# The issue order and depth of the first row gathers in a hybrid attention layer with expert retrieval

**Trace summary.** The page is one execution under the profiler, slowest core; times in us unless marked ns, Lnnn a source line. Parts: engine busy times, 40 slices in busy tenths (PEclk is TensorE's granted clock), DMA queues, the critical chain, the costliest instruction groups (busy, mean ns, idle before and its releaser), DMA issues. The chain is left out here.

```text
span 399.9 us, 4442 instructions; the slowest of 8 cores (395.6 to 399.9 us)
## 1 busy us (share of the span) xinstructions
PE 300.6 (75%) x1607; PEld 114.4 (29%) x1607; DVE 185.5 (46%) x518; ACT 72.0 (18%) x196; POOL 74.5 (19%) x93
## 2 busy tenths in 40 slices
PE   4979699999999774547482476788969577666675
PEld 1435364346333211213232322323312122111001
DVE  2280333430000501381879789999989545430001
ACT  1320222112001100002012341333124222120000
POOL 2000200000001200000042225323337523332000
PEclk9989788887788785665577555555589955556556
DMA  8999999999999999999879999999999999999993
GB/s 215 308 325 342 341 344 328 341 343 337 332 347 336 347 338 337 338 343 347 312 230 311 343 335 331 343 340 334 338 343 338 324 323 337 337 341 334 343 328 115
DMA packets 16750, 129.67 MB, mean 324 GB/s; under 512 B 2518, under 2 KB 3158, under 8 KB 5594
## 3 DMA queue, kind: packets, MB, share of 16 engines
q1 hardware_dynamic: 7352, 66.48, 49.5%
q0 software_dynamic: 9376, 62.90, 46.6%
HBM read 133.32 MB, written 0.26 MB: 334 GB/s over the span
## 5 line engine op out<-in xcount | busy, mean ns | idle before, releaser
L761 DVE CUSTOM_DVE_ANT_0 sq<-ring,psum 128x1024 f32<-128x1024 f32 x64 | 75.5, 1216 | 26.2 <-DMA ring<-in_peer_u,idx 24.8
L1096 PE MATMUL psum<-xt,ht 96*128 96x512 bf16 x128 | 58.3, 564 | 21.1 <-DVE dot L761 19.1
L1168 PE MATMUL psum<-ring,ht 128*32 128x512 f32 x248 | 51.6, 918 | 15.4 <-DMA ring<-in_peer_v,idx_v 15.1
L397 POOL DMA_INDIRECT ring<-in_peer_u,idx x32 | 30.2, 943 | 110.1 <-PE psum L847 67.4
L394 POOL DMA_INDIRECT ring<-in_peer_v,idx_v x31 | 30.8, 994 | 54.4 <-DVE dot L761 26.4
L988 PE MATMUL psum<-ring,ht 128*128 128x512 f32 x64 | 39.3, 746 | 0.0
L847 PE MATMUL psum<-ring,xt 128*32 128x256 f32 x256 | 25.1, 558 | 15.1 <-DMA ring<-in_w_pq 15.1
L1096 PEld LDWEIGHTS psum<-xt,ht 96*128 96x128 bf16 x128 | 9.4, 112 | 68.4 <-DVE dot L761 59.5
L873 PE MATMUL psum<-ring,ht 128*128 128x320 f32 x64 | 25.1, 521 | 0.0
L847 PE MATMUL psum<-ring,mixt 128*32 128x512 f32 x128 | 20.2, 780 | 5.7 <-DMA ring<-in_w_out 5.7
L501 ACT ACTIVATE dot_act<-dot 128x1 f32<-128x1 f32 x32 | 9.4, 294 | 77.2 <-DVE dot L761 77.1
(11 more groups left out here) (234 smaller groups left out, 298.3 us busy)
## 6 DMA issues: line engine op xcount, KB each, us to landing
ring<-in_w_z SPq DMA_DIRECT2D x8, 2048.0 KB, 33.1
ring<-in_w_out SPq DMA_DIRECT2D x8, 2048.0 KB, 18.5
ring<-in_w_pq SPq DMA_DIRECT2D x7, 2048.0 KB, 37.6
ring<-in_w_lat SPq DMA_DIRECT2D x8, 832.0 KB, 18.5
ring<-in_w_uq SPq DMA_DIRECT2D x4, 768.0 KB, 26.1
xt<-in_xt SPq DMA_DIRECT2D x4, 512.0 KB, 11.5
ring<-in_w_ukv SPq DMA_DIRECT2D x2, 1024.0 KB, 26.1
ring<-in_w_pq SPq DMA_DIRECT2D x2, 1024.0 KB, 37.7
```

What stands on the lines that cost most here:

```text
L397: G.indirect_dma_start(ring[:, (G0 + g) % SLOTS, :], None, d["peer_u"], bass.IndirectOffsetOnAxis(idx[:, half, pair:pair + 1], 0)).then_in ...
L761: V.tensor_tensor_reduce(junk[:, cs], ring[:, use % SLOTS, cs], psum[:, 4 + 2 * a:6 + 2 * a, :].rearrange("p b n -> p (b n)"), 1.0, 0.0, A ...
L1096: ins = MM(bank[4 + j], pick_row[0:PARTS * T, n % PAIRS].rearrange("p a n -> p (a n)"), x_rows[0:PARTS * T, QC * j:QC * (j + 1)], start=Tr ...
L1168: ins = MM(psum[T * j:T * (j + 1), 2, :], coefs[:, n, :], w[:, :, j, :], start=n == 0, stop=n == TILES - 2)
```

**Starting point.**

| | before |
|---|---|
| time, median of 3 runs (lowest to highest) | 402.29 us (401.01 to 402.46) |
| the profiled execution's own time | 401.8 us |
| its span, slowest core (all 8 cores) | 399.9 us (395.6 to 399.9) |
| TensorE / VectorE / ScalarE / GpSimd busy | 75% / 46% / 18% / 19% |
| DMA | 129.67 MB, mean 324 GB/s |
| DMA share of the chain of waits | 9% (one gather of `peer_v`, 36.05 us) |

**Task.**

```python
def peer_ffn(x, w_q, subkeys, u_tab, v_tab):      # the last part of the layer
    ...
        q = (xblk @ w_q).reshape(t, PEER_HEADS, 2, PEER_D_HALF)
        s = jnp.einsum('thpd,hpnd->thpn', q, subkeys).astype(jnp.float32)
        sv, si = lax.top_k(s, PEER_TOPK)
        ...
        experts = jnp.take_along_axis(cand_id, top_pos, axis=-1)
        g = jax.nn.softmax(top_s, axis=-1).astype(xblk.dtype)
        u = u_tab[experts]
        a = jax.nn.gelu(jnp.einsum('thkd,td->thk', u, xblk))
        vv = v_tab[experts]
        return jnp.einsum('thk,thkd->td', g * a, vv)

def reference(x, ...):
    h = rmsnorm(x)
    proj = h @ w_in
    ...                                            # gMLP group and latent attention
    x = x + concat(out_a, out_b) @ w_out
    return x + peer_ffn(rmsnorm(x), peer_w_q, peer_subkeys, peer_u, peer_v)
```

**Modification.** The number of places between a gather and the one whose landing it awaits goes from three to four. Gathers 0 and 1 no longer wait for any landing, gathers 2 and 3 wait for the last pair of query tiles, gathers 4 and 5 for the two single ones, and gathers 6 to 14 for the gather four places ahead. Order, sizes, slots and the waits for indices and free slots stay.

```diff
-IN_FLIGHT = 3
+IN_FLIGHT = 4
...
                 pool.wait_ge(*freed(G0 + g - SLOTS))
-                if g < 2:
+                if g in (2, 3):
                     pool.wait_ge(*landed(G0 - 4))
-                elif g < 4:
-                    pool.wait_ge(last_in[g - 2], 16)
-                elif g < LAG:
+                elif g in (4, 5):
+                    pool.wait_ge(last_in[g - 4], 16)
+                elif 5 < g < LAG:
                     pool.wait_ge(*landed(G0 + g - IN_FLIGHT))
```

**Predicted.** The prediction took the DMA engines to bound the kernel. From 402.29 us it subtracted 0.7 us for the first gather's earlier start and nothing for the deeper look-ahead, giving about 401.6 us, range 399.6 to 403.0.

**Outcome.** New time over old: 0.9955, so close to no change.

| | before | after |
|---|---|---|
| time, median of 22 runs each (lowest to highest) | 402.46 us (401.01 to 404.3) | 400.61 us (398.8 to 402.84) |
| ratio after / before, 95% interval | | 0.9955 [0.9941, 0.9969] |
| the profiled execution's own time | 401.8 us | 399.98 us |
| its span, slowest core (all 8 cores) | 399.9 us (395.6 to 399.9) | 398.2 us (395.8 to 398.2) |

The kernel became 1.8 us faster (0.45%; 95% interval 0.31% to 0.59%). The order of instructions on each engine is the same in both kernels; only the waits in front of the first gathers differ.

The account below looks back on a forecast made before the run.

Parts of the forecast that it names:

- the DMA engines' idle time and the bytes: Whole kernel: the DMA engines bound it; what counts is the bytes, which stay, and moments when the engines have nothing to move.
- the first gather's wait for a landing: Hand-over from query tiles to gathers: without this wait the first gather could start 0.9 us sooner; 0.7 us taken.
- the rest of the gap: Hand-over gap of 3.6 us beyond the first gather's wait: the indices come late, so it stays.
- the deeper look-ahead: Four gathers ahead should give nothing: with three in flight the engines are already busy 1.00 of 216 to 245 us.
- The strongest way to the other side: Early gathers share engines with the last query tiles; second half's retrieval is late by a microsecond or two; about 403.5 us.

**Why the prediction was right in its direction and too small.**

**The main cause.** The change makes the kernel 1.8 us faster because it takes 1.9 us of idle time from the DMA engines where the stream of query weights ends and the gathers begin. Idle time here is the length of a stretch times one minus its DMA share; between 190 and 245 us it is 2.6 us in the mean of the cores before and 0.7 us after. Idle time there goes into the end in full, within what the runs can tell: with the first two gathers held back until the last query tile had landed, it grew by 4.8 us and the time by 5.2 us (interval 4.1 to 6.2 of 400.4 us).

**That the DMA engines' idle time and the bytes set the time: right.** The chain that ends last hangs on a gather that landed 36 us after it was issued before and 38 us after, so a deep queue stands ahead of it in both. The bytes did not change (129.67 MB on core 0 in both). In seven comparisons with the kernel before, from -1.9 to +4.8 us of idle time, the change of the idle time lay within the interval of the time. In the profile before the single cores show it too: those with the most idle time (4.3 and 3.5 us) ended at 399.9 and 399.5 us, those with the least (1.15 and 1.35 us) at 396.1 and 395.6. In the changed kernel, where all cores but one have less than 1 us left, the spans don't follow it. No run shows that anything is made up later.

**That the first gather's wait for a landing is the term to remove, worth 0.9 us at most and 0.7 us taken: the term was right, its size was wrong.** Two readings made it too small. The profile page shows one core, and on it the first gather came 2.06 us after its indices, the shortest of the eight cores; the mean was 2.84 us and the longest 3.63. And the 1.16 us that were taken off it, as the time from a release to the start of a gather, came from a gather of v-rows at the end; in the changed kernel the first gather starts 0.29 to 0.30 us after its indices are written, on all eight cores. The wait that the change removes is 2.84 - 0.29 = 2.55 us in the mean, against 0.9 us in the sum. With this wait alone taken away the time fell by 0.6 us in one measurement and 1.0 us in another (ratios 0.9986 [0.9967, 1.0005] and 0.9976 [0.9957, 0.9996]), so the 0.7 us that stood in the sum is about what the early start alone does give. That is luck: more wait was removed, and part of it came back. In the two measurements 1.7 and 1.6 us of idle time went away between 190 and 205 us, and 0.7 and 0.8 us more than before appeared between 205 and 245 us.

**That the rest of the gap can't be won, since the indices come late: wrong.** The gap was put at 3.6 us on the page's core, core 0, of which 0.9 us were held to be the landing's. That core has the largest gap of the eight. Its DMA view before, from 196 to 216 us in slices of 0.5 us (tenths of share):

```profile
DMA  8795867454310075799999988999988979996999
```

The indices were written at 198.17 us and the first gather started at 200.23, but the share falls to 5 tenths or less from 199.5 us and comes back only at 203.0, 2.8 us after that start. So most of the gap lies behind the writing of the indices. A gather does not move its bytes at once: with the first gathers held back, so that the engines were empty, the first bytes came 1.8 to 3.0 us after the start (eight cores). The stretch before the first bytes is covered only if a gather starts that much before the query tiles run out, which is what the early start does. With the change the indices of core 0 came at nearly the same time (198.06 us), and its idle time between 190 and 245 us still fell from 4.3 to 1.7 us.

**That the deeper look-ahead gives nothing: wrong, and this is the step that failed by more than size.** It was argued from the stretch of 216 to 245 us, where three gathers kept the engines busy. But the change also alters what is queued between 200 and 216 us. With the first two gathers freed and nothing else changed, gathers 2 and 3 still wait for the two single query tiles. The last of these lands later beside the early gathers (gather 3 started at 205.9 and 205.2 us in two measurements, mean of the cores, against 204.2 before), and shares of 0.94 and 0.84 appear on a core between 205 and 215 us. In two measurements 1.6 and 1.9 us of idle time remain, against 0.7 and 1.1 with the whole change. With the early start and gathers 2 to 5 as in the change but three ahead from gather 6 on, 1.5 us of idle time appeared behind 215 us, and the ratio was 0.9974 [0.9954, 0.9994] against 0.9959 [0.9939, 0.9979] for the whole change on the same chip. These two intervals overlap, but the spans of all eight cores part the kernels: on that chip the mean span fell by 1.9 us with the whole change (1.6 to 2.2), by 0.8 us with the early start alone (0.6 to 1.1) and by 0.6 us with three ahead from gather 6 on (0.3 to 0.8). With all but the early start it fell by 0.4 us (0.2 to 0.6; ratio 0.9989 [0.9972, 1.0006]). So both parts are needed. Why three gathers were too few once the first six had been issued in a burst stays open.

**The strongest way to the other side: its first step happened, and no cost of it shows.** The prediction named late last query tiles as the way to a slower kernel, about 403.5 us, a price that stood above its own range of 399.6 to 403.0. They did come later, by 2.9 us in the mean of the cores (the gather that the last tile releases starts at 204.2 us before, 207.0 after), and on the slowest core TensorE waited 3.21 us for the last one. The Trainium skill, "DMA: Bandwidth & Descriptors", section "Queues, rings and completion order", states that each DMA engine takes turns between the queues that have work for it, a packet at a time. The query tiles that land 2.9 us later beside the early gathers agree with that. What hangs on the second half of the heads moved with it: the indices of the first v-gathers are written from 232.9 us on in the mean, against 231.1 before. They are used later than that. In the trace of the kernel after (start us, length us, engine, line), slowest core:

```profile
234.17 0.16 DVE L738 SCALAR_TENSOR_TENSOR idx_v<-early,idx 128x4 uint32<-128x4 f32 x1
...
240.03 1.00 POOL L394 DMA_INDIRECT ring<-in_peer_v,idx_v  x1 [0.27 <-issue]
```

The v-gather starts 5.7 us after its indices are there, the smallest such margin of the eight cores, and follows the gather before it by 0.27 us; so a delay of 1.8 us has room.

**The forecast as a whole.** 401.6 us, from 402.29, with no change above 0.5% as the likeliest case: the measured 400.61 us and 0.45% fit it. But the sum holds 0.7 us of the 1.8. The 1.1 us that it lacks came from the changed waits of the gathers behind the first two, which it put at nothing: with only the first two gathers freed the mean span of the cores was 1.1 us longer than with the whole change (0.8 to 1.4). That the gain stayed under 0.5% was close (interval 0.31% to 0.59%) and owes nothing to the argument.

**What to carry to other kernels.**

Where a kernel is bound by its DMA, look for the stretch in which one stream hands over to the next, and count its idle time on all cores and not on the page's alone; a microsecond there was worth about a microsecond at the end of this kernel. A stream whose first bytes come 1.8 to 3.0 us after its start, as here, has to be issued while the stream before it still has that much to move, and enough of it to last until the next gate opens: opening the first gate alone moved part of the gap behind the next one (of 1.6 to 1.7 us won, 0.7 to 0.8 came back). Slowing the tail of the old stream did no harm here, since what depends on it had 5.7 us of room.

**What was not expected of the hardware.**

- A gather of 128 rows of 8 KB issued into an empty queue moved its first bytes 1.8 to 1.9 us after POOL began it on five cores and 2.9 to 3.0 us after it on three (the run with the first gathers held back). The Trainium skill, "DMA: Bandwidth & Descriptors", section "Specifications", puts the first byte on GpSimd's path at about 1 us; the measurement of these indirect gathers is about two to three times that.
- Three gathers of 1 MB outstanding kept the engines busy between 216 and 245 us in the kernel before (idle 0.13 us of the 25 us from 220, mean of the cores), but not after a burst of six. With the change in place, but three ahead again from gather 6 on, the share fell to between 0 and 3 tenths for 1.6 us on one core, and the idle time from 215 to 245 us was 1.5 us in the mean.
